# Down projections of a float32 decoder layer: two ordinary units ahead of the last two half products, the fourth weight sum behind the residual

## The chip, the core and the metric

One Trainium2 chip; the program runs on one of its cores. The metric is the time of one execution on the device, in microseconds. The engines named below are TensorE (PE in the rows; PEld is its weight load), VectorE (DVE), ScalarE (ACT), GpSimd (POOL), and SyncE (SP), which here only issues transfers.

## The reference, cut to what matters

One decoder layer with 256 tokens, 1024 model columns and 2816 hidden columns, all in float32. Both feed-forward halves are the same code with different weights; the down projection is the last product in each.

```python
def swiglu(x, w_gu, w_down):
    gate, up = jnp.split(x @ w_gu, 2, axis=-1)
    return (jax.nn.silu(gate) * up) @ w_down

h = h + 0.5 * swiglu(rmsnorm(h, ffn1_norm[i]), ffn1_w_gu[i], ffn1_w_down[i])
h = h + hybrid_mixer(rmsnorm(h, mix_norm[i]), w_in[i], ...)          # begins with n @ W_in
h = h + 0.5 * swiglu(rmsnorm(h, ffn2_norm[i]), ffn2_w_gu[i], ffn2_w_down[i])
ple_gate = jax.nn.sigmoid(rmsnorm(h, ple_norm[i]) @ w_ple_gate[i])
h = h + ple_gate * (p[i] @ w_ple_proj[i])
out = rmsnorm(h, final_norm)
```

## The kernel before

Every float32 product is made of three passes of TensorE: each operand is split into a high part and a low part, and `exact3` adds high x high, high x low and low x high in PSUM. So every block of weights (a **unit**, 512 rows by 512 columns for most, 1 MB) passes four stages. SyncE loads it into one of four places of `raw` (two transfers of 512 KB). ScalarE writes the high part to `w_hi` (line 1313; `split` on ScalarE). VectorE subtracts and writes the low part to `w_lo` (line 1717; `split` on VectorE). TensorE multiplies. `w_hi` and `w_lo` have four places each, so a split may not begin before the unit four earlier has been multiplied. Each engine takes its instructions in the order in which the code writes them; waits are on counting semaphores: `lo_ready` counts finished low parts, `unit_done` finished units, `w_sums` finished weight sums, `raw_in` arrived transfers.

A down projection has 15 units, in the order of `DOWN_ITEMS`. The text names them as follows. **A0 to A3** are the ordinary units of output columns 0 to 511, entries `("n", 0, i)`; **B0 to B3** are those of columns 512 to 1023, entries `("n", 1, i)`. Number 3 of each has 2 chunks of 128 rows, the others 4. **S0 to S6** are half products, entries `("s", j)`: the first 1024 rows of the weights, cut in four quadrants, are done with seven products in place of eight (a Winograd scheme), each with half the matmuls of an ordinary unit. Their results are carried from one PSUM bank to the next by copies on ScalarE (the last two, lines 1466 and 1467, seed the two banks of columns 512 to 1023) and by additions into `h` on VectorE (line 1899). S1, S2, S3 and S5 take differences of quadrants, the **weight sums**, made by VectorE in place (line 1894, `down_sum`). The fourth sum writes S5's weights over S6's and reads S4's and the place of quadrant 11 in `raw`.

The order before is A0 S0 A1 S1 A2 S2 A3 S3 S6 S4 B0 S5 B1 B2 B3. VectorE runs four units ahead of TensorE in its code: iteration `d` of the loop in `ffn` ends with the split of unit `d + 4`. In iteration 7 stands the **residual**: four additions into `h` (line 1899), two more from columns 0 to 511 (line 1725), and the transposition into `h_sq` (line 1753), which starts a trip through DRAM on GpSimd's queue (`h_turn`); the next matrix needs `h` transposed. When it comes back, `h_part` makes `hT_hi` (ScalarE, line 1351) and `hT_lo` (VectorE, line 1789). The first unit of the next matrix waits for all of the latter (`h_ready`).

On SyncE's queue the loads of B1 and B0 wait for the low parts of A2 and A3, whose places they take. Then the queue waits for the fourth weight sum before B2, since B2 takes the place of quadrant 11, and each further load waits for `lo_ready` of the unit four earlier. **W0 and W1** are the first two units of `w_in`, which follow the first down projection; **P0 and P1** are the two of `w_ple_proj`, which follow the second.

Of the kernel before, what the change touches and what calls it, by code (L numbers as in the profile page):

```python
# [32 lines left out]
N = 512  # L33
# [45 lines left out]
DOWN_ITEMS = [("n", 0, 0), ("s", 0), ("n", 0, 1), ("s", 1), ("n", 0, 2), ("s", 2), ("n", 0, 3), ("s", 3), ("s", 6),  # L79
              ("s", 4), ("n", 1, 0), ("s", 5), ("n", 1, 1), ("n", 1, 2), ("n", 1, 3)]  # L80
DITEM = {item: d for d, item in enumerate(DOWN_ITEMS)}
# [46 lines left out]


def loads_of(u):  # L130

    return sum(v not in S_UNITS and v not in D_UNITS for v in range(u % RING, u + 1, RING))

# [81 lines left out]
def build(nc, x, p, ffn1_norm, ffn1_w_gu, ffn1_w_down, mix_norm, w_in, w_gk_up, b_gk, gla_out_norm,  # L215
# [6 lines left out]
    with ctx:  # L222
# [270 lines left out]
        def raw_of(u):  # L493

            if u in D_UNITS:
                f, j = D_UNITS[u]
                return down_quad(f, ("11", "11", "11", "12", "21", "22", "22")[j])
            if u in S_UNITS:
                f, j = S_UNITS[u]
                return quad(f, ("11", "11", "11", "12", "21", "11", "22")[j])  # L500
            return raw[:, u % RING, :chunks_of(u) * N]

# [5 lines left out]
        def _(sp):  # L508
# [20 lines left out]
            def unit(w, c0, col, u, wait=True):  # L529

                if wait:
                    free(u)
                nk = chunks_of(u)
                slot = u % RING
                wv = w.rearrange("(c p) f -> p c f", p=P)
                dst = raw[:, slot, :nk * N].rearrange("p (k f) -> p k f", k=nk)
                for a in range(2):
                    r = slice(a * nk // 2, (a + 1) * nk // 2)
                    sp.dma_start(dst[:, r, :], wv[:, c0 + r.start:c0 + r.stop, col:col + N]
                                 ).then_inc(raw_in[slot], 16)  # L540

            def ffn(f):
# [58 lines left out]
                sp.wait_ge(lo_ready, D0 + DITEM["n", 0, 3] + 1)  # L601
                down_n(1, 0, False)
                sp.wait_ge(w_sums, 8 * f + 8)
                down_n(1, 2)
                down_n(1, 3)

# [35 lines left out]
            ffn(0)  # L642
            for i, (b, kh) in enumerate(WIN_UNITS):
                if i == 6:
                    sp.wait_ge(h_back, 128)
                if i == 10:
                    sp.wait_ge(nat_back, 128)
                unit(w_in, CH * kh, WIN_BLOCKS[b][1], U_WIN + i)
            for v, (n, kh) in enumerate([(0, 1), (1, 1), (0, 0), (1, 0)]):
                unit(w_out, CH * kh, n * N, U_WOUT + v)  # L650
            sp.wait_ge(pr_back, 64 * MH // 2)
            ffn(1)
            for n in range(2):
                unit(w_ple_proj, 0, n * N, U_PROJ + n)
            for i, (n, kh) in enumerate(GATE_UNITS):
# [118 lines left out]
        def _(pe):  # L774
# [159 lines left out]
            def down_product(f, j):  # L934
# [3 lines left out]
                slot = u % RING  # L938
                bank = [bank_a, bank_d, bank_b, bank_c, down_acc(f, 1, 0), down_acc(f, 1, 1), bank_b][j]

# [13 lines left out]
                if j == 3:  # L954
                    pe.wait_ge(down_seeded, 4 * f + 2)
                if j == 4:
                    pe.wait_ge(down_seeded, 4 * f + 4)
                for k in range(CH):
# [57 lines left out]
            def ffn(f):  # L1016
                if f == 0:
                    first_pair()
                else:
                    second_pair()  # L1020
                for item in GU_ITEMS[4:]:
                    if item[0] == "n":
                        gu_unit(f, *item[1:])
                    else:
                        product(f, item[1])
                acc_free(B_DOWN[f])
                for d, item in enumerate(DOWN_ITEMS):
                    u = U_DOWN[f] + d
                    if item[0] == "s":
                        down_product(f, item[1])  # L1030
                        continue
                    n, i = item[1:]
                    B = B_DOWN[f] + n
                    if n == 0:

                        pe.wait_ge(act_lo, NB * f + min(2 * i + 6, NB))
                    if n == 1 and i == 3:
                        pe.wait_ge(acc_read, 2 * B_DOWN[f] + 2)
                        last_down(u, B % 2)
                    else:  # L1040
                        unit(u, u % RING, B % 2, from_aT, KC + CH * i, DOWN_CH[i], n == 0 and i == 0, i == 3)
# [246 lines left out]
        def _(act_e):  # L1288
            A = nc.scalar.activation

            def split(v):
# [16 lines left out]
                else:  # L1308
                    act_e.wait_ge(raw_in[slot], 32 * loads_of(v))
                if v >= RING:  # L1310
# [388 lines left out]
        def _(dve):  # L1699
# [213 lines left out]
            def ffn(f):  # L1913
# [92 lines left out]
                for d in range(13):  # L2006
# [9 lines left out]
                    if d == 3:  # L2016
                        part(10)
                    if d == 5:
                        down_sum(f, 3)
                    if d == 7:  # L2020
# [6 lines left out]
                        more_resid(f, 1, bank_c)  # L2027
                        dve.wait_ge(unit_done, D0 + DITEM["s", 6] + 1)
                        more_resid(f, 0, bank_b)
                        resid(2 * f + 1, 0, 0.5)  # L2030
                        h_squares(f)
                    if f == 0 and d == 10:
                        for q in range(3):
# [365 lines left out]
```

## Time and profile before

| | |
|---|---|
| time, median of 3 runs | 506.26 us (505.12 to 507.28) |
| the profiled execution: its own time | 506.1 us |
| its span, first to last instruction | 504.3 us |
| TensorE busy | 493.4 us, 98% of the span |
| VectorE busy | 428.7 us, 85% |
| ScalarE busy | 313.9 us, 62% |
| granted TensorE clock, mean | 0.997 |
| first down projection, to the start of `w_in` | 126.2 to 185.8 us |
| second down projection, to the start of `w_ple_proj` | 411.6 to 469.9 us |

The span is 1.8 us shorter than the execution's own time; what lies around it is not touched by the change. In a row of the timeline the first number is the start in us from the beginning of the span, the second the time that the instruction or the merged group took; what stands in square brackets at the end is the idle time just before it and what ended it. Matmuls and VectorE instructions follow each other at shorter distances than their durations, so a rate is read from one start to the next.

### The profile page before, as it was taken

Reading aid. Unit: us, or ns where it says so; the run is one execution under the profiler, and the core shown is the slowest. Engines: PE = TensorE matmul, PEld = TensorE weight load, DVE = VectorE, ACT = ScalarE, POOL = GpSimd, SP = SyncE. Lnnn points to the kernel's source line nnn. Section 1 sums busy time; section 2 is a strip of 40 time slices with the busy share of each in tenths; the row PEclk is TensorE's granted clock in tenths of the full one; section 3 lists DMA queues with packets and bytes.
Section 4 is the critical chain, followed back from the end, with each engine's and each line's share of the span. In section 5 each row is a group of like instructions: output and inputs, shape, how many; then the busy total and the mean of one; then the engine's idle time right before and its main releaser. Section 6 shows DMA issues by size and latency. Waiting matters only on the chain.

```text
span 504.3 us, 6585 instructions
## 1 busy us (share of the span) xinstructions
PE 493.4 (98%) x2418; PEld 401.4 (80%) x2418; DVE 428.7 (85%) x525; ACT 313.9 (62%) x391; POOL 102.9 (20%) x191
## 2 busy tenths in 40 slices
PE   8999999999999989999999999999999999999994
PEld 5888888888888778887787888888888888878873
DVE  4899998879999966788986779898977999996965
ACT  4885564664657466777774564638565545773747
POOL 1303222224310202130321010222222441202200
PEclk9999999999999999999999999999999999999998
DMA  8979667987785797849365948883698778449702
GB/s 264 378 252 384 207 209 240 282 290 251 253 259 173 224 366 228 338 130 360 98 217 194 317 146 283 277 266 108 196 332 275 264 236 283 132 156 281 293 22 83
DMA packets 77295, 120.33 MB, mean 239 GB/s; under 512 B 6190, under 2 KB 44760, under 8 KB 77136
## 3 DMA queue, kind: packets, MB, share of 16 engines
q1 hardware_dynamic: 67776, 93.34, 55.7%
q0 software_dynamic: 9184, 26.25, 15.3%
q8 instruction: 19, 0.31, 0.2%
q10 hardware_dynamic: 304, 0.33, 0.2%
q14 instruction: 12, 0.10, 0.1%
HBM read 107.56 MB, written 13.91 MB: 241 GB/s over the span
## 4 chain that ended last, share of the span: by engine, by line
PE 70%; DVE 16%; DMA 6%; issue 4%; ACT 1%; POOL 1%; SPq 0%; DVEq 0%; ACTq 0%
PE acc L776 58%; PE turn L776 7%; DVE w_lo L1717 6%; PE side L776 4%; DMA act_dram<-act_sq 2%; DVE raw L1894 2%; DMA act_in<-act_dram 1%; DVE h L1899 1%; DVE a_loT L1799 1%; DMA raw<-in_ffn_w_gu 1%; DVE raw_d L1894 1%; DMA h_dram<-h_sq 1%; DVE sT_lo L1863 1%; POOL act_in L684 1%; PE turn L816 1%
## 5 line engine op out<-in xcount | busy, mean ns | idle before, releaser
L1717 DVE TENSOR_TENSOR w_lo<-raw,w_hi 128x2048 fp32r<-128x2048 f32 (+1 forms) x88 | 194.7, 2224 | 26.3 <-ACT w_hi L1313 26.0
L1313 ACT ACTIVATE w_hi<-raw 128x2048 fp32r<-128x2048 f32 (+1 forms) x88 | 163.2, 1865 | 61.7 <-PE acc L776 31.5
L776 PE MATMUL acc<-w_hi,hT_hi 128*128 128x512 f32 x432 | 169.9, 394 | 1.7 <-issue 1.3
L776 PE MATMUL acc<-w_hi,hT_lo 128*128 128x512 f32 x432 | 168.2, 390 | 0.0
L776 PE MATMUL acc<-w_lo,hT_hi 128*128 128x512 f32 x432 | 168.1, 390 | 0.0
L776 PEld LDWEIGHTS acc<-w_hi,hT_hi 128*128 128x128 f32 x432 | 81.0, 188 | 21.4 <-issue 3.7
L776 PEld LDWEIGHTS acc<-w_hi,hT_lo 128*128 128x128 f32 x432 | 81.1, 188 | 17.1
L776 PEld LDWEIGHTS acc<-w_lo,hT_hi 128*128 128x128 f32 x432 | 81.1, 188 | 16.5 <-DVE w_lo L2249 0.4
L684 POOL DMA_DIRECT2D act_in<-act_dram x92 | 50.1, 551 | 107.0 <-DMA act_dram<-act_sq 84.1
L776 PE MATMUL acc<-w_hi,a_hiT 128*128 128x512 f32 x128 | 50.1, 391 | 1.5 <-DVE w_lo L1717 1.5
L776 PE MATMUL acc<-w_lo,a_hiT 128*128 128x512 f32 x128 | 49.9, 390 | 0.0
L776 PE MATMUL acc<-w_hi,a_loT 128*128 128x512 f32 x128 | 49.8, 389 | 0.0
L1376 ACT ACTIVATE silu_g<-acc,rstd 128x256 f32<-128x256 f32 x36 | 15.1, 472 | 48.8 <-PE acc L776 43.3
L679 POOL DMA_DIRECT2D act_dram<-act_sq x23 | 12.9, 563 | 86.4 <-DVE act_sq L1909 86.2
L776 PEld LDWEIGHTS acc<-w_hi,a_hiT 128*128 128x128 f32 x128 | 24.0, 188 | 7.3 <-DVE w_lo L1717 2.4
L776 PEld LDWEIGHTS acc<-w_hi,a_loT 128*128 128x128 f32 x128 | 24.0, 188 | 5.1
L776 PEld LDWEIGHTS acc<-w_lo,a_hiT 128*128 128x128 f32 x128 | 24.0, 188 | 4.9
L695 POOL DMA_DIRECT2D h_dram<-h_sq x5 | 2.8, 555 | 96.4 <-DVE h_sq L1753 96.4
L1827 DVE SCALAR_TENSOR_TENSOR act<-acc,rstd,silu_g 128x256 f32<-128x256 f32 x36 | 15.7, 480 | 3.4 <-ACT silu_g L1376 3.4
L1909 DVE STREAM_TRANSPOSE act_sq<-act 128x256 f32<-128x256 f32 x44 | 16.9, 424 | 0.9 <-DMA act_dram<-act_sq 0.6
L1359 ACT ACTIVATE a_hiT<-act_in 128x512 fp32r<-128x512 f32 x22 | 13.6, 619 | 3.7 <-DMA act_in<-act_dram 3.7
L776 PE MATMUL turn<-w_hi,sT_hi 128*128 128x512 f32 x40 | 15.6, 389 | 0.0
(276 smaller groups left out, 645.8 us busy)
## 6 DMA issues: line engine op xcount, KB each, us to landing
raw<-in_ffn_w_gu SPq DMA_DIRECT2D x74, 512.0 KB, 5.4
raw<-in_ffn_w_down SPq DMA_DIRECT2D x32, 512.0 KB, 4.9
raw<-in_w_in SPq DMA_DIRECT2D x24, 512.0 KB, 7.4
act_dram<-act_sq POOLq DMA_DIRECT2D x23, 256.0 KB, 4.9
act_in<-act_dram POOLq DMA_DIRECT2D x92, 64.0 KB, 3.9
raw_s<-in_ffn_w_gu SPq DMA_DIRECT2D x8, 512.0 KB, 7.8
raw_d<-in_ffn_w_down SPq DMA_DIRECT2D x8, 512.0 KB, 6.8
raw<-in_w_out SPq DMA_DIRECT2D x8, 512.0 KB, 5.3
```

Of the source, the lines that this page charges most:

```text
L679: pool.dma_start(act_dram[g % 2], act_sq[:]).then_inc(act_out, 16)
L684: pool.dma_start(act_in[32 * j:32 * j + 32, g % 2, :].rearrange("p (i e) -> p i e", i=4), bass.AP(tensor=act_dram.tensor, offset=g % 2 * P ...
L776: return nc.tensor.matmul(o, lhsT, rhs, start=start, stop=stop, skip_group_check=True)
L816: return nc.tensor.transpose(o, src, ident[:k, :k])
L1313: A(hi, raw_of(v), ACT.Copy).then_inc(hi_ready, 1)
L1359: A(dst.rearrange("p j (m i e) -> p (j m) i e", m=M, i=4), act_in[:, par, :].rearrange("p (i k e) -> p k i e", i=4, k=4), ACT.Copy).then_i ...
L1376: A(silu_g[:, m, :], gate_src(f, b, m)[:, 0:FB], ACT.Silu, scale=rstd[:, 2 * f, m:m + 1]).then_inc(silu_ready, 1)
L1717: V.tensor_tensor(lo, raw_of(v), hi.bitcast(F32), ALU.subtract).then_inc(lo_ready, 1)
L1799: V.tensor_tensor(lo.rearrange("p j (m i e) -> p (j m) i e", m=M, i=4), act_in[:, par, :].rearrange("p (i k e) -> p k i e", i=4, k=4), hi. ...
L1827: V.scalar_tensor_tensor(out=act[:, m, :], in0=gate_src(f, b, m)[:, FB:N], scalar=rstd[:, 2 * f, m:m + 1], in1=silu_g[:, m, :], op0=ALU.mu ...
L1894: V.tensor_tensor(out, a, b, ALU.subtract).then_inc(w_sums, 1)
L1909: ins = V.transpose(view(act_sq[:], [[P, 4], [64, 2], [1, 32]], 32 * m), view(src[:, m, :], [[32, 4], [P, 2], [1, 32]]))
```

## The change

The order becomes A0 S0 A1 S1 A2 S2 A3 S3 S6 B0 B1 S4 S5 B2 B3. S4's wait for the seeded banks goes to B0, which is now the first to add to them. S6 adds straight into the bank of columns 0 to 511, and VectorE's fourth addition into `h` no longer waits for it. The fourth weight sum is made after `h_sq`, in front of S4's low part. On SyncE's queue W0 (or P0) is loaded as soon as S3's low part is made, B2 waits for the fourth sum alone, B3 for B0's low part, W1 (or P1) for B1's. The places in `raw` of B0 and B1 stay what they were (`raw_slot`).

```diff
 DOWN_ITEMS = [("n", 0, 0), ("s", 0), ("n", 0, 1), ("s", 1), ("n", 0, 2), ("s", 2), ("n", 0, 3), ("s", 3), ("s", 6),
-              ("s", 4), ("n", 1, 0), ("s", 5), ("n", 1, 1), ("n", 1, 2), ("n", 1, 3)]
+              ("n", 1, 0), ("n", 1, 1), ("s", 4), ("s", 5), ("n", 1, 2), ("n", 1, 3)]
...
+RAW_SLOT = {U_DOWN[f] + DITEM["n", 1, i]: (U_DOWN[f] + (2, 0)[i]) % RING for f in range(2) for i in range(2)}
...
+            def first_next(f):
+
+                sp.wait_ge(lo_ready, U_DOWN[f] + DITEM["s", 3] + 1)
+                if f:
+                    unit(w_ple_proj, 0, 0, U_PROJ, False)
+                else:
+                    win_unit(0, False)
...
                 sp.wait_ge(lo_ready, D0 + DITEM["n", 0, 3] + 1)
                 down_n(1, 0, False)
+                first_next(f)
                 sp.wait_ge(w_sums, 8 * f + 8)
-                down_n(1, 2)
-                down_n(1, 3)
+                down_n(1, 2, False)
+                sp.wait_ge(lo_ready, D0 + DITEM["n", 1, 0] + 1)
+                down_n(1, 3, False)
+                sp.wait_ge(lo_ready, D0 + DITEM["n", 1, 1] + 1)
+                second_next(f)
...
-                bank = [bank_a, bank_d, bank_b, bank_c, down_acc(f, 1, 0), down_acc(f, 1, 1), bank_b][j]
+                bank = [bank_a, bank_d, bank_b, bank_c, down_acc(f, 1, 0), down_acc(f, 1, 1),
+                        down_acc(f, 0, 0)][j]
...
-                if j == 4:
-                    pe.wait_ge(down_seeded, 4 * f + 4)
...
+                    if n == 1 and i == 0:
+                        pe.wait_ge(down_seeded, 4 * f + 4)
...
-                    if d == 5:
-                        down_sum(f, 3)
...
                         more_resid(f, 1, bank_c)
-                        dve.wait_ge(unit_done, D0 + DITEM["s", 6] + 1)
                         more_resid(f, 0, bank_b)
                         resid(2 * f + 1, 0, 0.5)
                         h_squares(f)
+                        down_sum(f, 3)
```

VectorE in the first down projection, from S6's low part on. `raw_d22` holds S6's weights and later S5's, `raw_d21` holds S4's; `raw` holds ordinary units. Before:

```order
L1717 TENSOR_TENSOR w_lo_51<-raw_d22_53,w_hi_50 128x2048
L1894 TENSOR_TENSOR raw_d22_53<-raw_d21_55,raw_49 128x2048
L1717 TENSOR_TENSOR w_lo_51<-raw_d21_55,w_hi_50 128x2048
L1717 TENSOR_TENSOR w_lo_51<-raw_49,w_hi_50 128x2048
L1899 SCALAR_TENSOR_TENSOR h_52<-side,h_52 128x512 x3
L1899 SCALAR_TENSOR_TENSOR h_52<-turn,h_52 128x512
L1725 SCALAR_TENSOR_TENSOR h_52<-acc,h_52 128x512 x2
L1753 STREAM_TRANSPOSE h_sq_79<-h_52 128x16x32 x2
L1717 TENSOR_TENSOR w_lo_51<-raw_d22_53,w_hi_50 128x2048
L1717 TENSOR_TENSOR w_lo_51<-raw_49,w_hi_50 128x2048 x2
```

The same stretch of VectorE's queue in the changed kernel:

```order
L1748 TENSOR_TENSOR w_lo_51<-raw_d22_53,w_hi_50 128x2048
L1748 TENSOR_TENSOR w_lo_51<-raw_49,w_hi_50 128x2048 x2
L1930 SCALAR_TENSOR_TENSOR h_52<-side,h_52 128x512 x3
L1930 SCALAR_TENSOR_TENSOR h_52<-turn,h_52 128x512
L1756 SCALAR_TENSOR_TENSOR h_52<-acc,h_52 128x512 x2
L1784 STREAM_TRANSPOSE h_sq_79<-h_52 128x16x32 x2
L1925 TENSOR_TENSOR raw_d22_53<-raw_d21_55,raw_49 128x2048
L1748 TENSOR_TENSOR w_lo_51<-raw_d21_55,w_hi_50 128x2048
L1748 TENSOR_TENSOR w_lo_51<-raw_d22_53,w_hi_50 128x2048
L1748 TENSOR_TENSOR w_lo_51<-raw_49,w_hi_50 128x2048
```

Between S6's low part and the residual stood the sum, S4 and B0; now B0 and B1 stand there, and sum, S4, S5 and B2 come behind it.

SyncE's queue in the first down projection: the two transfers each of B1 and B0 are the first four rows. Before, they are followed by B2, B3 (half as large), W0 and W1:

```order
L539 DMA raw_49<-in_ffn1_w_down 128x2x512 [waits lo_ready]
L539 DMA raw_49<-in_ffn1_w_down 128x2x512
L539 DMA raw_49<-in_ffn1_w_down 128x2x512 [waits lo_ready]
L539 DMA raw_49<-in_ffn1_w_down 128x2x512
L539 DMA raw_49<-in_ffn1_w_down 128x2x512 [waits lo_ready,w_sums]
L539 DMA raw_49<-in_ffn1_w_down 128x2x512
L539 DMA raw_49<-in_ffn1_w_down 128x512 [waits lo_ready]
L539 DMA raw_49<-in_ffn1_w_down 128x512
L539 DMA raw_49<-in_w_in 128x2x512 [waits lo_ready]
L539 DMA raw_49<-in_w_in 128x2x512
L539 DMA raw_49<-in_w_in 128x2x512 [waits lo_ready]
L539 DMA raw_49<-in_w_in 128x2x512
```

In the changed kernel:

```order
L547 DMA raw_49<-in_ffn1_w_down 128x2x512 [waits lo_ready]
L547 DMA raw_49<-in_ffn1_w_down 128x2x512
L547 DMA raw_49<-in_ffn1_w_down 128x2x512 [waits lo_ready]
L547 DMA raw_49<-in_ffn1_w_down 128x2x512
L547 DMA raw_49<-in_w_in 128x2x512 [waits lo_ready]
L547 DMA raw_49<-in_w_in 128x2x512
L547 DMA raw_49<-in_ffn1_w_down 128x2x512 [waits w_sums]
L547 DMA raw_49<-in_ffn1_w_down 128x2x512
L547 DMA raw_49<-in_ffn1_w_down 128x512 [waits lo_ready]
L547 DMA raw_49<-in_ffn1_w_down 128x512
L547 DMA raw_49<-in_w_in 128x2x512 [waits lo_ready]
L547 DMA raw_49<-in_w_in 128x2x512
```

W0 went from behind B3 to behind B0; B1 is still loaded ahead of B0, though B0 is now multiplied first after S6, and B2 still stands behind the wait for the fourth sum.

## Rows read from the trace of the kernel before

**Rows 1.** The page, part 1: busy us, share of the span, instructions of each engine.
```profile
PE 493.4 (98%) x2418; PEld 401.4 (80%) x2418; DVE 428.7 (85%) x525; ACT 313.9 (62%) x391; POOL 102.9 (20%) x191
```

**Rows 2.** Timeline of TensorE: first matmuls of S4, S5, W0; then S4, S5.
```profile
158.87 0.39 PE L776 MATMUL acc<-w_hi,a_hiT 128*128 128x512 f32 x1
...
167.83 0.50 PE L776 MATMUL acc<-w_hi,a_hiT 128*128 128x512 f32 x1 [0.64 <-DVE w_lo L1717]
...
185.76 0.47 PE L776 MATMUL acc<-w_hi,hT_hi 128*128 128x512 f32 x1 [1.28 <-issue]
...
444.27 0.39 PE L776 MATMUL acc<-w_hi,a_hiT 128*128 128x512 f32 x1
...
453.46 0.50 PE L776 MATMUL acc<-w_hi,a_hiT 128*128 128x512 f32 x1 [0.87 <-DVE w_lo L1717]
```

**Rows 3.** The chain of work that ended last: start, us, what; one ordinary unit.
```profile
50.00 5.44 PE acc L776 x24
```

**Rows 4.** Timeline of VectorE in the first down projection.
```profile
151.07 2.29 DVE L1717 TENSOR_TENSOR w_lo<-raw_d,w_hi 128x2048 fp32r<-128x2048 f32 x1
153.46 2.29 DVE L1894 TENSOR_TENSOR raw_d<-raw_d,raw 128x2048 f32<-128x2048 f32 x1
155.67 2.29 DVE L1717 TENSOR_TENSOR w_lo<-raw_d,w_hi 128x2048 fp32r<-128x2048 f32 x1
...
160.08 2.14 DVE L1899 SCALAR_TENSOR_TENSOR h<-side,h 128x512 f32<-128x512 f32 x3
...
165.52 2.25 DVE L1717 TENSOR_TENSOR w_lo<-raw_d,w_hi 128x2048 fp32r<-128x2048 f32 x1
...
172.09 0.69 DVE L2036 TENSOR_TENSOR lrw_pad<-lrw,lrw_pad 128x128 fp32r<-128x128 f32 x3
...
174.67 2.29 DVE L1717 TENSOR_TENSOR w_lo<-raw,w_hi 128x2048 fp32r<-128x2048 f32 x1 [0.19 <-ACT w_hi L1313]
181.26 2.29 DVE L1717 TENSOR_TENSOR w_lo<-raw,w_hi 128x2048 fp32r<-128x2048 f32 x1 [4.30 <-ACT w_hi L1313]
183.48 2.18 DVE L1789 SCALAR_TENSOR_TENSOR hT_lo<-h_in,gains,hT_hi 128x128 fp32r<-128x128 f32 x8
```

**Rows 5.** Timeline of ScalarE there: B0's high part, second seed, W0, W1.
```profile
155.05 1.92 ACT L1313 ACTIVATE w_hi<-raw 128x2048 fp32r<-128x2048 f32 x1 [1.74 <-DMA raw<-in_ffn_w_down]
...
157.39 0.55 ACT L1467 ACTIVATE acc<-side 128x512 f32<-128x512 f32 x1
...
172.72 1.92 ACT L1313 ACTIVATE w_hi<-raw 128x2048 fp32r<-128x2048 f32 x1 [4.19 <-DMA raw<-in_w_in]
179.32 1.92 ACT L1313 ACTIVATE w_hi<-raw 128x2048 fp32r<-128x2048 f32 x1 [4.68 <-DMA raw<-in_w_in]
```

**Rows 6.** Timeline of SyncE's queue: the issues of W0 (its first transfer) and W1.
```profile
167.80 0.38 SPq L539 DMA_DIRECT2D raw<-in_w_in  x1
...
170.00 0.88 SPq L539 DMA_DIRECT2D raw<-in_w_in  x2
```

**Rows 7.** Issues: transfers, KB, median us to landing; of 140 to 141 us (B1).
```profile
raw<-in_ffn_w_down SPq DMA_DIRECT2D x2, 512.0 KB, 4.4
```

**Rows 8.** The same view of 148 to 149.2 us (B0).
```profile
raw<-in_ffn_w_down SPq DMA_DIRECT2D x2, 512.0 KB, 5.5
```

**Rows 9.** The same view of 433 to 434 us (B0 in the second down projection).
```profile
raw<-in_ffn_w_down SPq DMA_DIRECT2D x2, 512.0 KB, 5.0
```

**Rows 10.** Timeline of VectorE and ScalarE in the second down projection.
```profile
439.46 1.92 ACT L1313 ACTIVATE w_hi<-raw 128x2048 fp32r<-128x2048 f32 x1 [0.75 <-DMA raw<-in_ffn_w_down]
...
442.30 0.58 ACT L1467 ACTIVATE acc<-side 128x512 f32<-128x512 f32 x1
...
445.11 0.69 DVE L1799 TENSOR_TENSOR pT_lo<-act_in,pT_hi 128x512 fp32r<-128x512 f32 x1
445.71 2.14 DVE L1899 SCALAR_TENSOR_TENSOR h<-side,h 128x512 f32<-128x512 f32 x3
...
451.16 2.25 DVE L1717 TENSOR_TENSOR w_lo<-raw_d,w_hi 128x2048 fp32r<-128x2048 f32 x1
```

More of the change, by code:

```diff
@@ L127, with raw_slot @@
 D_UNITS = {U_DOWN[f] + DITEM["s", j]: (f, j) for f in range(2) for j in range(7)}
+RAW_SLOT = {U_DOWN[f] + DITEM["n", 1, i]: (U_DOWN[f] + (2, 0)[i]) % RING for f in range(2) for i in range(2)}
+def raw_slot(u):
+    return RAW_SLOT.get(u, u % RING)
 def loads_of(u):
-    return sum(v not in S_UNITS and v not in D_UNITS for v in range(u % RING, u + 1, RING))
+    return sum(v not in S_UNITS and v not in D_UNITS and raw_slot(v) == raw_slot(u) for v in range(u + 1))
 def h_backs(i):
@@ L500, in raw_of @@
                 return quad(f, ("11", "11", "11", "12", "21", "11", "22")[j])
-            return raw[:, u % RING, :chunks_of(u) * N]
+            return raw[:, raw_slot(u), :chunks_of(u) * N]
         GU_W = [ffn1_w_gu, ffn2_w_gu]
@@ L533, in unit @@
                 nk = chunks_of(u)
-                slot = u % RING
+                slot = raw_slot(u)
                 wv = w.rearrange("(c p) f -> p c f", p=P)
@@ L540, in unit, with win_unit, second_next @@
                                  ).then_inc(raw_in[slot], 16)
+            def win_unit(i, wait=True):
+                b, kh = WIN_UNITS[i]
+                unit(w_in, CH * kh, WIN_BLOCKS[b][1], U_WIN + i, wait)
+            def first_next(f):
[4 more added lines that the diff above has]
+                    win_unit(0, False)
+            def second_next(f):
+                if f:
+                    unit(w_ple_proj, 0, N, U_PROJ + 1, False)
+                else:
+                    win_unit(1, False)
             def ffn(f):
@@ L642, in _ @@
             ffn(0)
-            for i, (b, kh) in enumerate(WIN_UNITS):
+            for i in range(2, len(WIN_UNITS)):
                 if i == 6:
@@ L647, in _ @@
                     sp.wait_ge(nat_back, 128)
-                unit(w_in, CH * kh, WIN_BLOCKS[b][1], U_WIN + i)
+                win_unit(i)
             for v, (n, kh) in enumerate([(0, 1), (1, 1), (0, 0), (1, 0)]):
@@ L652, in _ @@
             ffn(1)
-            for n in range(2):
-                unit(w_ple_proj, 0, n * N, U_PROJ + n)
             for i, (n, kh) in enumerate(GATE_UNITS):
@@ L1308, in split @@
                 else:
-                    act_e.wait_ge(raw_in[slot], 32 * loads_of(v))
+                    act_e.wait_ge(raw_in[raw_slot(v)], 32 * loads_of(v))
                 if v >= RING:
```

## The prediction

> **What bounds the kernel now.** I read the busy times first. TensorE is busy for 98% of the span [rows 1], so a change that leaves the matmuls as they are can win only where TensorE stands still, and can lose wherever it makes TensorE wait. The timeline of TensorE shows where that is. An ordinary unit takes 5.44 us [rows 3], a half product and B3 half of it, 2.72. In the first down projection S4 starts at 158.87 [rows 2], so S5 could start 2.72 + 5.44 = 8.16 us later, at 167.03; it starts at 167.83: 0.80 lost. From there S5, B1, B2 and B3 need 2.72 + 5.44 + 5.44 + 2.72 = 16.32, which ends at 184.15; W0 starts at 185.76: 1.61 lost. In the second, S4 starts at 444.27 and S5 at 453.46 in place of 452.43: 1.03 lost [rows 2]. So the whole prize is 0.80 + 1.61 + 1.03 = 3.4 us, 0.7% of the time.
>
> Then I read what these starts wait for. S5 waits for its low part, which VectorE begins at 165.52, behind the residual (160.08 to 165.52) [rows 4]. W0 waits for `hT_lo` (183.48), behind W1's low part (181.26), behind W1's high part on ScalarE, which had waited 4.68 us for W1's load [rows 4, 5]. VectorE is the engine whose queue matters here; ScalarE and the loads set when it can go on.
>
> The distances that I use, start to start: a low part or a sum 2.21 (153.46 to 155.67); the residual with `h_sq` 5.44 (160.08 to 165.52); from a low part's start to the matmul that it releases 2.31 (165.52 to 167.83 [rows 2, 4]); from a high part's start to its low part 1.94 (179.32 to 181.26 [rows 4, 5]); from the start of a VectorE instruction of this size to the issue of a load that it releases 2.28 (165.52 to 167.80 [rows 4, 6]); from a load's issue to its high part 4.92 (167.80 to 172.72 [rows 5, 6]).
>
> **The change, part by part: the first down projection.** Nothing ahead of B0 moves, and B0's load is issued where it was, since its place in `raw` still comes free with A3's low part. It had arrived at 155.05, and ScalarE stood 1.74 us waiting for it [rows 5]. Before, that cost nothing: VectorE filled the time with the fourth sum (153.46) and S4's low part (155.67) [rows 4], both now behind the residual. Now B0 is the next unit, and VectorE is idle from the end of S6's low part (151.07 + 2.21 = 153.28) until 155.05 + 1.94 = 156.99. That is 3.7 us lost on the queue that matters.
>
> B0 then needs the seeds as well. Before, the second seed ended at 157.39 + 0.55 = 157.94, one high part behind 155.05 [rows 5]. Now B0's and B1's high parts stand ahead of it; one more is at most its 1.92 us: 159.86. TensorE is ready for B0 at 158.87 (S4's old start), so it stands about 1.0 us. B0 and B1 run from 159.9 to 170.8.
>
> VectorE: B0's low part 156.99, B1's 159.20, residual 161.41, sum 166.85, S4's low part 169.06, so S4 multiplies from 169.06 + 2.31 = 171.37. TensorE stood for 0.6 us. S4 and S5 end at 171.37 + 5.44 = 176.81.
>
> B2's load waits for the sum: issue at 166.85 + 2.28 = 169.13, high part 174.05, low part 175.99, matmul 178.30. TensorE stands for 1.5 us. Before, B2 was loaded behind the sum at 153.46 and was never late; all that the later sum holds up on SyncE's queue is B2, B3 and W1, and B2 is the one that TensorE comes to first.
>
> B2 and B3 end at 178.30 + 8.16 = 186.46. W0 needs more from VectorE: from B2's low part 2.21, the constants and B3 2.39 (172.09 to 174.67, less 0.19 idle), W0 2.21, W1 2.22 (181.26 to 183.48), `hT_lo` up to the matmul 2.28 (183.48 to 185.76) [rows 2, 4]: 11.31 us, so 187.30. W0 starts 1.5 us later than before (185.76). The waits for W0's and W1's loads are gone, as the change wants, but what they hid, VectorE's queue, ends later.
>
> **The second down projection.** B0 arrives at 439.46, and the seeds end at 439.46 + 2.89 + 1.92 = 444.27, where 2.89 is the old distance from B0's high part to the seeds' end in [rows 5]; the old seeds ended at 442.88 [rows 10]. TensorE wants B0 at 444.27 too: no stall. VectorE: B0's low part 441.40, B1's 443.61, `pT_lo` 445.82 (0.60), residual 446.42 (5.45), sum 451.87 (both distances from [rows 10]), S4's low part 454.08, its matmul 456.39. B1 ends at 444.27 + 10.88 = 455.15: 1.2 us lost. S5 ends at 461.83. B2: issue 451.87 + 2.28 = 454.15, high part 459.07, low part 461.01, matmul 463.32: 1.5 us lost. B3 ends at 471.48; before, by the same count, 453.46 + 16.32 = 469.78. That is 1.7 us later, and all that follows (the projection, the trip of `h`, the gate) hangs on it.
>
> **Parts that I cost at nothing.** S6 into another bank and the dropped wait: the same matmuls, and the residual's last two additions wait for S6 anyhow, which ends at 158.87 while they come at about 165. W0's and P0's early loads stand behind B0's in the same queue; W0's own load took 4.92 us although W1's was issued 2.2 us behind it [rows 5, 6], so a load that follows need not slow one that leads. If it did, up to the price of a crowded load (below) would come on B0. The trip of `h` starts 1.3 us later in the first (161.41 against 160.08), 0.7 in the second; what it feeds, `h_part`, stands behind W1's (P1's) low part in any case. The loads of the next units wait for B2's low part, which is 6 us later (175.99; before 172.09 - 2.21 = 169.88 [rows 4]). W0 and W1, 10.9 us, cover that in the first. In the second the gate's first unit is issued at 461.01 + 2.28 = 463.29 and multiplied 4.1 us (18 matmuls of the projection) behind 471.48, so its high part may come at 475.6 - 2.31 - 1.94 = 471.3, 8.0 us behind its issue; a crowded load of 9.32 us would cost 1.3 us. I take nothing, and keep that for the range.
>
> **Sum.** 1.5 + 1.7 = 3.2 us. The profiled execution took 506.1 us, 0.2 under the median of the runs, so 506.26 + 3.2 = 509.5.
>
> **Rivals.**
> 1. *The loads come sooner.* B0's transfers took 5.5 us (median) in the first and 5.0 in the second down projection, B1's, the same size, only 4.4 [rows 7 to 9]. If B0 lands like B1, both chains begin 1.1 and 0.6 us earlier and move as a whole: 3.2 - 1.7 = 1.5, so 507.8, within 0.5%. For it: the same engine issues both. Against it: what shares the time with B0's load is unchanged up to its issue.
> 2. *Faster.* If B0 never keeps VectorE waiting, its queue runs on from 153.28: residual 157.70, sum 163.14, B2's load at 165.42, low part 172.28, W0 at 172.28 + 11.31 = 183.59. That wins 2.2 us, and the second projection its 1.0: 503.1. It decides at B0's arrival: 153.28 - 1.94 = 151.34, against 155.05 in the rows. Speaking for it: TensorE has 10.88 us of ordinary work before S4 now. Against: only a load 3.7 us quicker gives it.
> 3. *Crowded loads.* B2 is loaded while the trip of `h` runs on GpSimd's queue. W1 was issued at 170.00 in the same company, and its high part came at 179.32: 9.32 us [rows 5, 6], 4.4 more than W0. If B2 pays that in both projections: 509.5 + 8.8 = 518.3. Against it: B2 is issued at the very distance behind `h_sq` at which W0 was, ahead of the trip's way back, and W0 took 4.92.
>
> The Trainium skill (DMA: Bandwidth & Descriptors, "Issuing engines are not separate DMA queues") says that transfers interleave on the same 16 DMA engines whichever engine issues them. Taken alone it speaks for the third rival, a B2 at W1's price and 518.3; the trace has both cases, W1 as the rule has it and W0 hardly touched, and W0 is the nearer row.
> 4. *The change doesn't reach the end:* the stalls only change places. It would need B0's and B2's waits to add up to the 3.4 us now lost, and gives 506.3.
>
> **How the numbers follow.** Forecast with both late loads (508.0 to 511): 0.58. Loads sooner, or stalls that only change places (506 to 508): 0.22. Crowded loads (511 and more): 0.13. Faster: 0.07. A measurement of this kernel can tell about 0.5%, 2.5 us, from no change: 508.8. Of the forecast's 0.58 some 0.09 lies below that. Slower: 0.49 + 0.13 = 0.62; same: 0.22 + 0.09 = 0.31; faster 0.07. The range leaves out the faster case and most of the crowded one, under 0.2: 506.0 to 513.0.
>
> **What would show it.** VectorE idle ahead of B0's low part in both projections, 3.7 us in the first, ended by ScalarE, which waits for the load; TensorE waiting at B0 (first only, about 1 us), at S4 (0.6 and 1.2) and at B2 (1.5 each), and none at S5; ScalarE no longer waiting for W0; W0 about 1.5 us later counted from S6's end. It is wrong if B0 lands some microseconds earlier than before, or if B2 is there when S5 ends.

## The result, and the profile after

| | before | after |
|---|---|---|
| median of 4 runs of each | 506.77 us | 516.33 us (514.65 to 517.51) |
| the profiled execution / its span | 506.1 / 504.3 us | 516.42 / 514.6 us |
| first down projection, A0 to W0 | 59.53 us | 66.67 us |
| from there to the second | 225.87 us | 225.88 us |
| second down projection, A0 to P0 | 58.33 us | 62.31 us |
| from there to the end | 34.34 us | 33.87 us |

The changed kernel takes 1.019 times as long (95% interval 1.015 to 1.023). Both down projections grow, by 7.1 and 4.0 us, and nothing else does. The forecast had the direction, but 1.5 and 1.7 us.

The page of the changed kernel: busy us of each engine (compare [rows 1]), and the granted clock in tenths over 40 slices of 12.9 us.

```profile
PE 497.4 (97%) x2418; PEld 404.6 (79%) x2418; DVE 428.9 (83%) x525; ACT 313.9 (61%) x391; POOL 102.9 (20%) x191
PEclk9999999999997999999999999999999999998999
```

The work of VectorE and ScalarE is the same. TensorE is busy 4.0 us longer with the same 2418 matmuls, and two slices show a lower clock: the one from 154 us and the one from 463 us. So part of the loss isn't waiting at all. Matmul by matmul, the timeline of TensorE has the following rows in the first down projection (B0, then inside B0, B2, W0); they answer to [rows 2].

```profile
158.26 0.39 PE L806 MATMUL acc<-w_hi,sT_lo 128*128 128x512 f32 x1
162.43 0.79 PE L806 MATMUL acc<-w_hi,a_hiT 128*128 128x512 f32 x1 [3.78 <-ACT acc L1498]
163.02 0.63 PE L806 MATMUL acc<-w_lo,a_hiT 128*128 128x512 f32 x1
163.45 0.63 PE L806 MATMUL acc<-w_hi,a_loT 128*128 128x512 f32 x1
163.88 0.63 PE L806 MATMUL acc<-w_hi,a_hiT 128*128 128x512 f32 x1
...
167.69 0.40 PE L806 MATMUL acc<-w_hi,a_hiT 128*128 128x512 f32 x1
167.93 0.39 PE L806 MATMUL acc<-w_lo,a_hiT 128*128 128x512 f32 x1
...
183.14 0.50 PE L806 MATMUL acc<-w_hi,a_hiT 128*128 128x512 f32 x1 [1.68 <-DVE w_lo L1748]
...
192.52 0.47 PE L806 MATMUL acc<-w_hi,hT_hi 128*128 128x512 f32 x1 [0.92 <-issue]
```

Matmuls normally start 0.23 us apart. Start against start, TensorE loses 4.3 us at B0 (162.43 in place of 158.49, and 0.36 at the next), 1.8 at B2 and 1.1 at W0: 7.2 us, against 2.2 before. The eleven matmuls behind the wait for B0 start 0.43 apart, about double, which is the 1.2 GHz level of the clock; eleven times 0.20 is another 2.2 us. S4 and S5 don't wait. The same view of the second down projection (S4, B2 and what follows it):

```profile
462.77 0.50 PE L806 MATMUL acc<-w_hi,a_hiT 128*128 128x512 f32 x1 [0.69 <-DVE w_lo L1748]
...
470.82 0.50 PE L806 MATMUL acc<-w_hi,a_hiT 128*128 128x512 f32 x1 [2.32 <-DVE w_lo L1748]
...
471.78 0.63 PE L806 MATMUL acc<-w_hi,a_hiT 128*128 128x512 f32 x1
472.20 0.63 PE L806 MATMUL acc<-w_lo,a_hiT 128*128 128x512 f32 x1
...
475.04 0.40 PE L806 MATMUL acc<-w_hi,a_loT 128*128 128x512 f32 x1
```

Here 0.85 is lost at S4 and 2.47 at B2, 3.3 against 1.0 before, and eight matmuls at the 1.2 GHz level add 1.6. Busy time and clock by stretch, in the changed kernel (the clock stands behind POOL's busy time; before, both stretches had 1.00):

```profile
160.00:168.00 8.00, 5.57 (x14) 4.38 (x15) 7.86 (x8) 4.20 (x4) 0.00 (x0) 0.57 0.01 3
471.00:476.00 5.00, 5.00 (x16) 3.96 (x17) 3.95 (x6) 3.37 (x6) 0.00 (x0) 0.66 0.98 325
```

In the second stretch TensorE is busy for all 5.00 us and gets through 16 matmuls; before it got through 24.

VectorE in the first down projection, from S6's low part on (compare [rows 4]):

```profile
150.71 2.28 DVE L1748 TENSOR_TENSOR w_lo<-raw_d,w_hi 128x2048 fp32r<-128x2048 f32 x1
159.65 4.49 DVE L1748 TENSOR_TENSOR w_lo<-raw,w_hi 128x2048 fp32r<-128x2048 f32 x2 [6.66 <-ACT w_hi L1344]
164.06 2.14 DVE L1930 SCALAR_TENSOR_TENSOR h<-side,h 128x512 f32<-128x512 f32 x3
...
169.51 2.25 DVE L1925 TENSOR_TENSOR raw_d<-raw_d,raw 128x2048 f32<-128x2048 f32 x1
171.68 4.49 DVE L1748 TENSOR_TENSOR w_lo<-raw_d,w_hi 128x2048 fp32r<-128x2048 f32 x2
180.79 2.29 DVE L1748 TENSOR_TENSOR w_lo<-raw,w_hi 128x2048 fp32r<-128x2048 f32 x1 [4.63 <-ACT w_hi L1344]
```

and the high parts that end its two idle times, on ScalarE (B0 and B1, B2; then B2 of the second down projection; compare [rows 5]):

```profile
157.70 3.71 ACT L1344 ACTIVATE w_hi<-raw 128x2048 fp32r<-128x2048 f32 x2 [6.59 <-DMA raw<-in_ffn_w_down]
...
178.85 1.92 ACT L1344 ACTIVATE w_hi<-raw 128x2048 fp32r<-128x2048 f32 x1 [2.85 <-DMA raw<-in_ffn_w_down]
...
466.53 1.92 ACT L1344 ACTIVATE w_hi<-raw 128x2048 fp32r<-128x2048 f32 x1 [2.70 <-DMA raw<-in_ffn_w_down]
```

The order is the forecast one, and so are the two holes, ahead of B0 and ahead of B2. But B0 arrives at 157.70 instead of 155.05, so the first hole has 6.7 us instead of 3.7. B2's load, issued at 171.79 and 460.54 on SyncE's queue,

```profile
171.79 1.86 SPq L547 DMA_DIRECT2D raw<-in_ffn_w_down  x4
...
460.54 2.14 SPq L547 DMA_DIRECT2D raw<-in_ffn_w_down  x4
```

needs 7.06 and 5.99 us up to its high part, where the forecast took 4.92.

Why B0 came late stands on GpSimd's queue, which issues a small transfer of the mixer's bias row (12 KB) and, when that has landed, one of 1.5 MB that spreads it. Changed kernel:

```profile
140.51 0.53 POOL L774 DMA_DIRECT2D bias_row_dram<-bias_row  x1
146.36 0.57 POOL L776 DMA_DIRECT2D bias_skew_dram<-bias_row_dram  x1 [5.32 <-DMA bias_row_dram<-bias_row]
```

Kernel before:

```profile
139.47 0.53 POOL L744 DMA_DIRECT2D bias_row_dram<-bias_row  x1
141.58 0.57 POOL L746 DMA_DIRECT2D bias_skew_dram<-bias_row_dram  x1 [1.57 <-DMA bias_row_dram<-bias_row]
```

In this execution the small transfer came just behind B1's load (139.67) and took 3.7 us longer to land than before, so the big one moved 4.8 us, onto B0's load (148.01). The DMA view of 148.6 to 151.6 us of the changed kernel:

```profile
DMA packets 87, 1.07 MB, mean 356 GB/s; under 512 B 0, under 2 KB 0, under 8 KB 0
...
q0 software_dynamic: 87, 1.07, 102.6%
...
raw<-in_ffn_w_down SPq DMA_DIRECT2D x1, 512.0 KB, 9.3
```

Only GpSimd's queue (q0) moves, in pieces of 12 KB. B0's two transfers, one issued ahead of this stretch and one in it, have no packet in it; the second took 9.3 us, and the median of the two is 8.8 where it was 5.5 [rows 8]. Before, the big transfer had the engines to itself earlier, from 145.5 to 148.5 us,

```profile
q0 software_dynamic: 94, 1.14, 101.6%
```

and B0's load was issued at 148.38, just as it ended. The Trainium skill (DMA: Bandwidth & Descriptors, "Queues, rings and completion order") says that a DMA engine drains a whole packet of several descriptors from one queue before it turns to the next queue; this trace agrees: the transfer has 128 pieces, which is 8 for each of 16 engines, and from 148.6 to 151.6 us its pieces followed each other with no packet of SyncE's between them.

In the traces of all kernels, those of the experiments below included, B0's lateness goes with the order of two issues. In the seven executions (the kernel before, e1, e4, e6, e7, e10, e12) in which the small transfer was issued 0.3 us or more ahead of the load of about 140 us (B1's; B0's in e3 and e7), GpSimd stood 1.5 to 1.6 us for it; in the three (the changed kernel, e9, e11) in which it came 0.5 us or more behind and the big one wasn't held, 5.1 to 5.3 us, and B0's high part began at 157.2 to 157.7. In e3 the two were issued together, and it was 4.0. Its issue lies between 138.4 and 140.7 us, behind a trip of the activations on the same queue; why that trip ends earlier or later isn't shown. The changed kernel has one trace, so that B0 was late in its other three runs too is likely from their times and clocks (0.989 to 0.991, the profiled one 0.988), but not shown.

### The profile page after: what moved, and what is told of

It reads as the page before. It is cut to its first block, busy times and chain, and to the rows that moved or that the text cites. A ratio compares the mean times of both kernels' runs of the same rounds, so it can differ in the third digit from the quotient of the medians.

```text
span 514.6 us, 6581 instructions
## 1 busy us (share of the span) xinstructions
PE 497.4 (97%) x2418; PEld 404.6 (79%) x2418; DVE 428.9 (83%) x525; ACT 313.9 (61%) x391; POOL 102.9 (20%) x191
## 4 chain that ended last, share of the span: by engine, by line
PE 70%; DVE 16%; DMA 5%; issue 5%; ACT 3%; SPq 0%; DVEq 0%; ACTq 0%
PE acc L806 57%; PE turn L806 7%; DVE w_lo L1748 6%; DMA raw<-in_ffn_w_down 5%; PE side L806 4%; DVE raw L1925 3%; ACT w_hi L1344 2%; DVE h L1930 1%; PE turn L846 1%; DVE act_sq L1940 1%; DVE a_loT L1830 1%; DVE raw_d L1925 1%; DVE sT_lo L1894 1%; DVE act L1858 1%; DVE h L1756 0%
## 5 line engine op out<-in xcount | busy, mean ns | idle before, releaser
L806 PE MATMUL acc<-w_hi,a_hiT 128*128 128x512 f32 x128 | 52.0, 406 | 8.5 <-DVE w_lo L1748 4.7
L806 PE MATMUL acc<-w_hi,a_loT 128*128 128x512 f32 x128 | 51.4, 401 | 0.0
L806 PE MATMUL acc<-w_lo,a_hiT 128*128 128x512 f32 x128 | 51.3, 401 | 0.0
L806 PEld LDWEIGHTS acc<-w_hi,a_hiT 128*128 128x128 f32 x128 | 25.1, 196 | 15.4 <-DVE w_lo L1748 6.0
L709 POOL DMA_DIRECT2D act_dram<-act_sq x23 | 12.9, 562 | 86.2 <-DVE act_sq L1940 86.1
L1344 ACT ACTIVATE w_hi<-raw_d 128x2048 fp32r<-128x2048 f32 x6 | 11.5, 1915 | 16.6 <-DVE raw_d L1925 15.2
```

Source lines behind the costliest of these rows:

```text
L709: pool.dma_start(act_dram[g % 2], act_sq[:]).then_inc(act_out, 16)
L806: return nc.tensor.matmul(o, lhsT, rhs, start=start, stop=stop, skip_group_check=True)
L1344: A(hi, raw_of(v), ACT.Copy).then_inc(hi_ready, 1)
```

## The experiments

All medians are compared with runs of the kernel before on the same chip: 506.62 us for e1 to e4, 507.25 for e6, e7, e9 and e10, 507.57 for e11 to e13.

**1. The sum back in its old place**, with the new order and the early loads (e4_sum_back).

```diff
                     if d == 5:
+                        down_sum(f, 3)
...
                         h_squares(f)
-                        down_sum(f, 3)
```

> The changed kernel, with the fourth weight sum back in front of B0's low part, so that it fills VectorE's idle time and B2 can be loaded early. Theory L: TensorE still waits at B0 (3.8 us in the first projection, with the slow clock behind it), but B2's waits (1.7 and 2.3 us) and the second projection's wait at S4 (0.7) go, and W0 moves up by about 3 us; the second projection has the slow clock no more. Together 6 to 7 us: about 510. Rival (the loss is B0's arrival alone): no more than 1 us better than 516.3.

503.31 us, 0.9942 of before (0.9901 to 0.9983): faster than before, where I had expected slower. Five of its six runs took 502.4 to 504.6 us, one 508.67. The timeline of TensorE has a single wait left in the two down projections together, for the seeds of the first:

```profile
159.36 0.50 PE L806 MATMUL acc<-w_hi,a_hiT 128*128 128x512 f32 x1 [0.78 <-ACT acc L1498]
```

B0's high part began at 154.62 here, and B2, loaded from 155.34 on, is never waited for. Without the sum's move the change is a gain of 3 us; with it, a loss of 9.6.

**2. Each part alone, put into the kernel before.** The sum behind the residual (e10_sum_alone), the new order (e9_order_alone), W0 and P0 loaded early (e6_loads_alone).

```diff
 # e10_sum_alone
-                    if d == 5:
-                        down_sum(f, 3)
...
                         h_squares(f)
+                        down_sum(f, 3)
...
 # e9_order_alone: as the changed kernel, with the edit of experiment 1, and
-                first_next(f)
...
                 down_n(1, 3, False)
+                first_next(f)
...
 # e6_loads_alone (the loads of W0 and P0 leave their old places)
                 down_n(1, 0, False)
+                first_next(f)
...
+                if i:
+                    unit(w_in, CH * kh, WIN_BLOCKS[b][1], U_WIN + i)
...
+            unit(w_ple_proj, 0, N, U_PROJ + 1)
```

> The kernel before, with one part of the change alone: the fourth sum behind the residual, in front of S5's low part. Theory L: B0's wait for its load (VectorE's hole) opens here too, so the residual begins about 1 us earlier at most, S5's low part stands one sum later (2.2 us) and B2's load 11 us later, behind the trip of h. TensorE waits about 2 us at S5 and at W0 again, in the second projection the same: 509 to 511. Rival (the sum's place is harmless, the order of the units does the harm): within 1 us of 506.6.

> One part of the change alone, the order of the units: the fourth sum stands in front of B0's low part and W0 and P0 are loaded behind B3. Theory L: B2, B3 and W0 are loaded 10 us ahead of their use, so the early load of W0 is worth nothing: 503.3, as with the sum alone put back. Rival (the gain of that kernel came from the early loads): 505 or more, with TensorE waiting at W0.

> The kernel before, with one part of the change alone: W0 and P0 are loaded as soon as S3's low part is made. Theory L: the early loads have little to win, since W1's load stays where it was (its place comes free with B1's low part) and it was W1's that held ScalarE last; W0's wait of TensorE falls from 1.4 us by at most that, S5's waits of 0.8 and 1.0 stay: 505 to 506.6 against 506.6. Rival C (early loads crowd the others): B0 arrives later, behind S4 it does no harm, but the time is 507 or more.

The sum alone costs 7 us: 514.5 us, 1.013 (1.0092 to 1.0169). That is more than expected, because S5's high part reads the sum's result too: with the sum just ahead of it, S5's low part waits not only for the sum (165.11) but also for ScalarE,

```profile
169.34 2.29 DVE L1717 TENSOR_TENSOR w_lo<-raw_d,w_hi 128x2048 fp32r<-128x2048 f32 x1 [1.98 <-ACT w_hi L1313]
```

so in the old order S5 is the unit that waits, and both waits are followed by matmuls at 0.43 us, ten and thirteen of them:

```profile
171.68 0.80 PE L776 MATMUL acc<-w_hi,a_hiT 128*128 128x512 f32 x1 [4.38 <-DVE w_lo L1717]
...
460.68 0.79 PE L776 MATMUL acc<-w_hi,a_hiT 128*128 128x512 f32 x1 [3.49 <-DVE w_lo L1717]
```

The order alone gives 503.15 us, 0.9942 (0.9911 to 0.9973), in two groups of runs, 501.9 to 503.4 and 506.7 to 507.6. The profiled one is of the upper group, and in it B0 came late (its high part at 157.25), TensorE waited 3.4 us for B0, and eight matmuls behind that were slow; so a late B0 takes the gain of the order away, though the sum is in its old place and W0 isn't loaded early. The early loads alone give 503.84 us, 0.9943 (0.9922 to 0.9965), 3.4 us where I had expected 1.4 at most. W1's load profits: its issue to its high part is 7.0 us (from 169.61) where [rows 5, 6] have 9.32, with W0's load no longer beside it, and W0's wait is gone:

```profile
176.60 1.92 ACT L1322 ACTIVATE w_hi<-raw 128x2048 fp32r<-128x2048 f32 x1 [4.13 <-DMA raw<-in_w_in]
```

But this trace shows only 1.5 us of the 3.4 in the down projections (58.05 in place of 59.53 in the first, 58.28 and 58.33 in the second); it is 2.6 us shorter than the one of before as a whole, and the other 1.1 lie outside the down projections, in differences of 0.5 us at most. So the size that belongs to the early loads is 1.5 us as far as a cause is shown. The two parts gain 4.1 and 3.4 us by their medians, and together, in experiment 1, 3.3: they are not to be added. The third loses more than both gain.

**3. B0's lateness.** W0 and P0 loaded where they were (e1_no_early); the bias transfers behind both trips of `h` (e2_skew_late); B0 loaded ahead of B1 (e3_swap); the big bias transfer held until B0 has arrived (e13_skew_behind_b0).

```diff
 # e2_skew_late
+            h_turn(1, 0)
+            h_turn(1, 1)
...
             pool.dma_start(row_dram, bias_row[:]).then_inc(row_out, 16)
...
-            h_turn(1, 0)
-            h_turn(1, 1)
...
 # e3_swap (with their places in raw; B3 now waits for B1's low part)
                 sp.wait_ge(lo_ready, D0 + DITEM["n", 0, 2] + 1)
-                down_n(1, 1, False)
+                down_n(1, 0, False)
                 sp.wait_ge(lo_ready, D0 + DITEM["n", 0, 3] + 1)
-                down_n(1, 0, False)
+                down_n(1, 1, False)
...
 # e13_skew_behind_b0
             pool.wait_ge(row_out, 16)
+            b0 = U_DOWN[0] + DITEM["n", 1, 0]
+            pool.wait_ge(raw_in[RAW_SLOT[b0]], 32 * loads_of(b0))
             pool.dma_start(skew_dram, ...)
```

> The changed kernel, with W0's and P0's loads issued behind B3's again. Theory L (the loss is B0's late arrival and B2's late load, both on VectorE's queue): W0's high part never waited in the changed kernel and does not stand ahead of B2, so the time stays within 1 us of the changed kernel's 516.3; B0's high part still begins about 9 us behind its issue in the first down projection (157.70 against 148.01). Rival C (the early loads crowd B0's): B0 arrives up to 3 us sooner, as in the kernel before (6.7 us behind its issue), and the time falls to about 513.

> The changed kernel, with GpSimd's two transfers of the position bias (bias_row, bias_skew: 1.5 MB) moved behind both trips of h in the first down projection's end, away from B0's load. Theory L with the bias transfer as the cause of B0's lateness: B0 arrives about 5 us behind its issue in place of 9.7, TensorE's wait at B0 falls from 3.8 us to about 1 (the seeds), the drop of the clock behind it goes, and W0 starts 3 to 4 us earlier: about 512.5. The second down projection is as before. Rival C (the early loads): B0 arrives as late as it did, 516.3. If the moved transfers then hold up GpSimd's later trips, the middle of the program gets longer instead, which the trace would show.

> The changed kernel, with B0 loaded first (into A2's place) and B1 second (into A3's place). Theory L: B0 is there 8 us earlier, so its low part follows S6's at once and fills VectorE's hole; but B1 arrives when B0 did (157.7), its low part begins at 159.65 in place of 161.85, and the residual, the fourth sum, B2's load and W0 all move up by only 2.2 us. The seeds stand behind B1's high part on ScalarE, so TensorE still waits at B0 until about 160.9. In the second projection the same 2.2 us. About 512. Rival (the sum behind the residual alone is the loss, B0's arrival is not): no change, 516.

> The changed kernel, but GpSimd issues the 1.5 MB transfer of the bias rows only when B0's load of the first down projection has arrived (some 153 us, before the first trip of h). Theory (the bias transfer holds B0's load up): B0's high part at about 153 us instead of 157.7, TensorE's wait for B0 1 us or none instead of 4.3, no slow matmuls behind it: the first down projection 60.5 to 62 us long as in the kernel with the bias transfers behind both trips (60.6), and the middle as in the changed kernel (225.9): 510 to 512 us. Rival (B0 is late for another reason, or the bias transfer now does the same to W0's and B2's loads): 515 to 517 us.

e1 takes 516.07 us, like the changed kernel. In its profiled execution B0's high part came at 155.08, not late as I had expected, and TensorE waited 1.1 us for it. By itself that would fit the rival, early loads that crowd B0; what rules it out is that B0 was late in e9 without the early load, and on time in e4 (154.62) and e12 (155.03) with it. What e1 won at B0 it lost elsewhere: TensorE waited 2.8 us for B2, with eight slow matmuls behind it, W0 came at 191.09, and the second down projection took 63.04 us. With B0 out of the bias transfer's way, TensorE doesn't wait for it at all: in e13

```profile
153.16 3.72 ACT L1346 ACTIVATE w_hi<-raw 128x2048 fp32r<-128x2048 f32 x2 [2.13 <-PE acc L808]
```

the first down projection takes 61.20 us instead of 66.67, and the whole 512.54 us (511.48 to 514.7), 1.0112 (1.0069 to 1.0155), 3.8 less than the changed kernel; some of the 5.5 goes again in the second projection, where B2's load took 7.06 us this time and TensorE waited 3.5 for it. e2 shows the same first down projection (60.62), but its transfers now delay what the mixer needs: the middle grows by 8.5 us, and the whole is 1.0215 times the time before (1.0168 to 1.0263). e3, with B0 loaded first, takes 510.77 us, 1.0066 (1.0029 to 1.0102): B0's hole is gone in both projections, B2's waits stay (2.51 and 2.45). So B0's arrival was worth 4 to 5.5 us. The rest of the loss, 1.1% in e13, where B0 is waited for no longer, is what the later sum does to S4 and B2, less what the order gains.

**4. B2's load.** SyncE waits for B2's arrival before it issues B3 and W1 (e12_followers).

```diff
                 down_n(1, 2, False)
+                sp.wait_ge(raw_in[(D0 + DITEM["n", 1, 2]) % RING], 32 * loads_of(D0 + DITEM["n", 1, 2]))
```

> The changed kernel, but SyncE waits until B2 has arrived before it issues B3 and W1 (P1). Theory (the loads issued within 2 us behind B2 slow it down): from B2's issue to its high part 4.9 us instead of 7.1 and 6.0, B2's wait 1 to 2 us shorter in both projections; 513 to 515 us, unless W1, issued 3 us later, makes W0 wait instead. Rival (B2 is slowed by the trip of h on GpSimd's queue, or by W0's load): B2's time stays at 6 to 7 us, and the total at 516 or some us above it, since B3 and W1 come later.

516.33 us, 1.0172 (1.0123 to 1.0222): no gain. B2 is 5.80 us from issue to high part in both projections, against 7.06 and 5.99 in the changed kernel. In the other five traces with the late sum and loads behind B2 (e1, e2, e3, e11, e13) it is 5.9 to 7.1, so those loads cost B2 0.1 to 1.3 us, differently in each execution, and 0.9 over the forecast's 4.92 are left without them. Where these come from stays open: the trip of `h` runs in the same time, but before it began at 165.89, 1.91 us ahead of W0's load [rows 6], which is B2's distance in e12 too, and W0 took 4.92. A kernel with the trip moved wasn't tried. That B3 and W1, later by 3 us, give the gain back is likely, but not shown. Its profiled execution (512.72 us, the lowest of four) is worth a look for another reason: B0 came at 155.03 there, as the forecast assumed, and TensorE's waits for B0, S4, B2 and W0 are

```profile
159.76 0.50 PE L807 MATMUL acc<-w_hi,a_hiT 128*128 128x512 f32 x1 [1.10 <-ACT acc L1499]
171.35 0.50 PE L807 MATMUL acc<-w_hi,a_hiT 128*128 128x512 f32 x1 [0.41 <-DVE w_lo L1749]
179.21 0.50 PE L807 MATMUL acc<-w_hi,a_hiT 128*128 128x512 f32 x1 [2.13 <-DVE w_lo L1749]
188.48 0.47 PE L807 MATMUL acc<-w_hi,hT_hi 128*128 128x512 f32 x1 [0.81 <-issue]
```

against 159.9, 171.37, 178.30 and 187.30 in the forecast: on time up to S4, then 0.9 late at B2, which is what its load took beyond 4.92, and 1.2 at W0.

**5. The clock.** Eight matmuls that nothing reads, in front of TensorE's wait for B2 (e11_warm).

```diff
+                        if n == 1 and i == 2:
+                            for _ in range(8):
+                                mm(bank_a, a_hiT[:, 0, 0:P], a_hiT[:, 0:2, :].rearrange("p c t -> p (c t)"), True, True)
```

> The changed kernel with eight matmuls of 512 columns more in each down projection, ahead of TensorE's wait for B2, into the bank that S3's result no longer needs; they keep TensorE busy for some 1.8 us of that wait (0.23 us apart), and nothing reads them. Theory (a long wait lets the granted clock fall, and the matmuls behind it pay): the eight matmuls at 471.8 to 475.0 us that follow each other at 0.43 us instead of 0.23 are gone, some 1.6 us less in the second down projection, 514 to 515 us. Rival (the clock falls for another reason): slow matmuls stay where they are, 516 us, or up to 2 us more if the added matmuls hold up TensorE's queue.

514.02 us, 1.0132 (1.01 to 1.0164). The added matmuls lie in the wait, and those behind it start 0.23 us apart:

```profile
467.55 1.97 PE L806 MATMUL turn<-a_hiT 128*128 128x512 f32 x8
469.99 0.50 PE L806 MATMUL acc<-w_hi,a_hiT 128*128 128x512 f32 x1 [0.46 <-DVE w_lo L1751]
470.33 0.40 PE L806 MATMUL acc<-w_lo,a_hiT 128*128 128x512 f32 x1
470.56 0.40 PE L806 MATMUL acc<-w_hi,a_loT 128*128 128x512 f32 x1
470.79 0.40 PE L806 MATMUL acc<-w_hi,a_hiT 128*128 128x512 f32 x1
```

The second down projection takes 60.86 us instead of 62.31 while the wait itself (1.9 filled, 0.6 idle) is as long as before. The mean granted clock is 0.995 to 0.998 in its four runs, against 0.988 to 0.991 in those of the changed kernel. This speaks for the theory that the slow matmuls there came of TensorE standing still in front of them. The stage and the clocks carry it, not the whole time, whose interval overlaps that of the changed kernel (1.015 to 1.023), and not the one trace alone, since some waits of this length, left empty, had no slow matmul behind them (last section). The wait for B0 in the first, left empty, kept its slow matmuls (seven).

**6. A better version**: B0 loaded ahead of B1, the sum in its old place, early loads, and the seeds one iteration earlier on ScalarE (e7_swap_sum_seeds: the edits of e3 and e4, and this).

```diff
-                    if d == 7:
+                    if d == 6:
                         act_e.wait_ge(acc_read, 2 * B_DOWN[f])
```

> The changed kernel with three mends: the fourth sum back in front of B0's low part, B0 loaded ahead of B1, and ScalarE's two seeds ahead of B1's high part. Theory L: none of TensorE's waits in either down projection is left (the sum alone left 0.9 us at B0, for the seeds): 502 to 503 against 506.6 before, and no run with the slow clock. Rival: B1's late arrival takes B0's place, and TensorE waits for B1's low part; then 503.3 or more.

503.62 us (503.03 to 504.16), 0.9929 (0.9905 to 0.9952): better than both kernels and the most even of all, though its median is no lower than that of e4 or e9. TensorE waits nowhere in the down projections (57.12 and 57.39 us). Of the 3.3 us won there some 1.3 are given back behind the second, at the gate's first unit, where the trip of `h` is the last to come:

```profile
480.37 0.50 PE L805 MATMUL acc<-w_hi,hT_hi 128*128 128x512 f32 x1 [1.42 <-DVE hT_lo L1819]
```

## Why the prediction was right in its direction and wrong in its size

- **The order of events was right.** VectorE's two holes, TensorE's waits at B0 and B2 in the first and at S4 and B2 in the second, none at S5, no wait of ScalarE for W0: all as forecast. S4's wait in the first (0.6) is gone, since B0's late arrival puts VectorE 2.7 us back (159.65 for 156.99), but TensorE by as much and its slow matmuls besides. With B0 on time the same chain gave the forecast starts up to S4 (experiment 4).
- **B0's arrival was the first mis-sized term.** "B0's load is issued where it was" was true (148.01), "155.05" was not: 157.70. The step that failed is the one against the first rival, "what shares the time with B0's load is unchanged up to its issue": the bias transfer came 4.8 us later. I priced the seeds and the hole from one row of an execution in which it had got out of the way in time. Whether it does is decided by a microsecond on GpSimd's queue, so on this point the forecast had bad luck as well; e1 and e12 had the forecast arrival. That is 3.3 us more at B0 than forecast, and e13 shows that it is the bias transfer.
- **B2's load was the second.** 4.92 us was W0's price; 7.06 and 5.99 came true, 5.80 without followers. The third rival, crowded loads, goes the right way, at most 1.3 us by e12, and its 9.32 was too much for B2; the 0.9 that are left have no cause shown.
- **The granted clock was the term that is missing from the sum.** 2.2 and 1.6 us behind the waits for B0 and B2. In the down projections of before TensorE waited 1.44 us at most and no matmul behind a wait was slow, so nothing there spoke of it.
- **"Parts that I cost at nothing": W0's early load wasn't worth nothing.** It takes the wait at W0 out of the old order (e6: 1.5 us in the trace, 3.4 by the medians). In the changed kernel its gain can't be seen (e1 takes the same time).
- **The sums.** First: forecast waits 1.0, 0.6, 1.5 and, at W0, 0.8 (187.30 less 186.46), 3.9; measured 7.2 and 2.2 of clock. Second: forecast 2.7; measured 3.3 and 1.6. The excess, 5.5 and 2.2, is 7.7 us. Less the 0.4 by which A0 starts earlier and the 0.5 that the end is shorter it is 6.8; the forecast of 509.5 and the profiled 516.4 are 6.9 apart.
- **The parts.** What I thought of as one change pulls in opposite directions: the order and the early loads gain, the sum's move loses, and a late B0 costs what it costs on top of either (e9). The forecast never priced each edit by itself; e4 and e9 reach about the prize of 3.4 us (3.3 and 4.1).

## What to carry to other kernels

When a step is moved back in one queue, follow what it releases to the end: here the sum released a buffer, the buffer a load, and the load the unit that TensorE needed next, and that load must be priced in the company in which it will run, not in that of its best row. A transfer that was early enough only because other work hid it needs a margin once it is next in line; look for a big background transfer whose start depends on a small one. And to a wait of TensorE belong the matmuls behind it: filling one with work that nobody reads went with 1.5 us less in that stage.

## What was not expected of the hardware

- A 1.5 MB transfer in pieces of 12 KB on GpSimd's queue kept SyncE's transfers off all 16 DMA engines for over 3 us (87 of 87 packets from 148.6 to 151.6 us); B0's two transfers took 8.8 us (median) instead of 5.5 [rows 8].
- Matmuls at 0.43 us, the 1.2 GHz level, stood behind ten waits of TensorE between 2.3 and 4.5 us long in these traces, five to thirteen matmuls each time. Six waits of 2.3 to 3.3 us had none behind them, and no shorter wait in the down projections had. Waits of much the same length went both ways (2.47 in the changed kernel with eight, 2.51 in e3 with none), so the cost of one wait differs from run to run. The Trainium skill (TensorE: Matmul & The Clock Gate, "HAM oscillation — how this bites in real kernels") describes waits for data that let the clock fall, with the next matmuls paying for it; experiment 5 agrees, as the slow matmuls went when the wait was filled, and the six waits without any show that not every wait of this length does it.
